# Masks of a windowed attention moved from their own matmuls into the unused contraction rows of the scores

**Trace summary.** How to read it: one execution, slowest core, us unless ns; L and a number is a source line. 1 busy time by engine, 2 the same in 40 slices (tenths; PEclk the granted TensorE clock), 3 DMA queues, 4 the chain that set the end, 5 groups by cost and what they waited for, 6 DMA issues and landing times.

```text
span 2463.7 us, 68315 instructions; the slowest of 8 cores (2459.9 to 2463.7 us)
## 1 busy us (share of the span) xinstructions
PE 2339.3 (95%) x20832; PEld 1420.0 (58%) x20832; DVE 1785.4 (72%) x4664; ACT 1326.3 (54%) x2279; POOL 1375.6 (56%) x1498
## 2 busy tenths in 40 slices
PE   3599999999999999999999999999999999999996
PEld 2256556656655665655655655665665566565563
DVE  1177777777777778777778777777777877877873
ACT  1155555556556555555555555555555655555552
POOL 2255565566556556556546556556555655655653
PEclk8799999999999999999999999999999999999998
DMA  9952655755655642333585243233233233233222
GB/s 152 160 86 67 119 96 88 124 98 92 118 100 95 117 90 60 76 90 64 148 223 146 67 90 74 62 90 80 57 86 90 60 76 90 63 73 90 62 65 66
DMA packets 360835, 231.01 MB, mean 94 GB/s; under 512 B 298400, under 2 KB 333728, under 8 KB 358688
## 3 DMA queue, kind: packets, MB, share of 16 engines
q1 hardware_dynamic: 325152, 192.05, 33.1%
q0 software_dynamic: 35328, 34.61, 11.5%
HBM read 157.38 MB, written 50.86 MB: 85 GB/s over the span
## 4 chain that ended last, share of the span: by engine, by line
PE 63%; DVE 14%; issue 11%; ACT 6%; DMA 3%; DVEq 1%; POOL 0%; ACTq 0%; POOLq 0%; SPq 0%
PE P L372 29%; PE P L363 13%; PE P L451 10%; DVE lf L751 4%; DMA Win<-w_in 3%; PE pb L418 2%; DVE tR L837 2%; DVE S L796 1%; DVE tR L838 1%; PE pms L441 1%; PE pb L428 1%; PE pb L419 1%; PE pb L429 1%; PE pc L378 1%; ACT tQ L588 1%
## 5 line engine op out<-in xcount | busy, mean ns | idle before, releaser
L372 PE MATMUL P<-Win,xT 128*128 128x512 bf16 (+1 forms) x4608 | 1017.1, 371 | 31.3 <-DMA Win<-w_in 31.1
L372 PEld LDWEIGHTS P<-Win,xT 128*128 128x128 bf16 x4608 | 428.9, 98 | 462.3 <-issue 50.0
L363 PE MATMUL P<-xT,Win 128*128 128x128 bf16 x8192 | 496.9, 221 | 29.2 <-DMA Win<-w_in 23.9
L363 PEld LDWEIGHTS P<-xT,Win 128*128 128x128 bf16 x8192 | 478.0, 99 | 59.3 <-issue 30.4
L451 PE MATMUL P<-Wout,OT 128*128 128x512 bf16 x2048 | 485.6, 381 | 3.9 <-DMA OT<-O_bf 3.9
L995 POOL TENSOR_TENSOR qa<-tR 128x256 bf16<-128x256 f32 x128 | 94.0, 735 | 526.3 <-DVE tR L835 526.2
L451 PEld LDWEIGHTS P<-Wout,OT 128*128 128x128 bf16 x2048 | 192.1, 98 | 218.4 <-issue 8.3
L854 DVE SCALAR_TENSOR_TENSOR O_bf<-pms,rden,gate_a 128x64 bf16<-128x64 f32 x1024 | 220.0, 276 | 64.4 <-DVE rden L848 64.2
L621 ACT ACTIVATE PTc<-pb 128x512 bf16<-128x512 f32 x256 | 152.5, 596 | 207.7 <-PE pb L429 200.9
L1013 POOL TENSOR_TENSOR xr<-xr,tY 128x1024 f32<-128x1024 f32 x64 | 150.5, 2352 | 177.3 <-DVE tY L861 177.3
L616 ACT ACTIVATE PTp<-pb 128x512 bf16<-128x512 f32 x240 | 142.4, 593 | 184.0 <-PE pb L419 184.0
(11 more groups left out here) (95 smaller groups left out, 3898.1 us busy)
## 6 DMA issues: line engine op xcount, KB each, us to landing
xt<-x SPq DMA_DIRECT2D x64, 512.0 KB, 4.1
xr<-x SPq DMA_DIRECT2D x64, 512.0 KB, 3.7
x<-xr SPq DMA_DIRECT2D x32, 512.0 KB, 4.1
out<-xr SPq DMA_DIRECT2D x32, 512.0 KB, 3.0
Win<-w_in POOLq DMA_DIRECT2D x12, 1024.0 KB, 22.6
w_in<-w_in POOLq DMA_DIRECT2D x12, 1024.0 KB, 15.0
Win<-w_in SPq DMA_DIRECT2D x12, 1024.0 KB, 10.6
Wout<-w_out POOLq DMA_DIRECT2D x2, 2048.0 KB, 18.8
```

Of the source, the lines that this page charges most:

```text
L363: ins = pe.matmul(bank[:, hh * 128:(hh + 1) * 128], lhsT=Wg[j][:, c, hh * 128:(hh + 1) * 128], rhs=xT[:, c, :], start=(c == 0), stop=(c == 7))
L372: ins = pe.matmul(bank[:, 0:w], lhsT=xT[:, c, :], rhs=Wg[j][:, c, :], start=(c == 0), stop=(c == 7))
```

**Timings so far.**

| | before |
|---|---|
| time, median (us) | 2468.66 |
| profiled execution (us), span of its slowest core | 2465.25, 2463.7 |
| TensorE busy: matmuls, weight loads | 95%, 58% of the span |
| VectorE, ScalarE, GpSimd busy | 72%, 54%, 56% |
| granted TensorE clock, eight cores | 0.980 to 0.987 of full speed |
| TensorE in the 40 slices, tenths busy | `3599999999999999999999999999999999999996` |
| chain that ended last | PE 63%, DVE 14%, issue 11%, ACT 6%, DMA 3% |

**Reference program.**

```python
def sliding_window_attention(q, k, v, sinks):   # 16 query heads, 2 key heads, 64 wide, blocks of 128
    ...
    s = jnp.einsum('bnqkgd,bnskd->bnkgqs', qb, kw).astype(jnp.float32) * ATT_SCALE   # kw: previous and own block
    diff = qpos - kpos
    band = (diff >= 0) & (diff < WINDOW)
    ...
    s = jnp.where(mask[None, :, None, None, :, :], s, NEG_INF)
    ...
    p = jax.nn.softmax(jnp.concatenate([s, sink], axis=-1), axis=-1)[..., :-1]
    o = jnp.einsum('bnkgqs,bnskd->bnqkgd', p.astype(v.dtype), vw)

def hybrid_layer(x, w_in, w_out, g_pre, g_post, lb, g_head, sinks):
    h = rms_norm(x, g_pre)
    proj = jnp.einsum('bsd,de->bse', h, w_in)
    ...
    o_h = hgrn2(q_h, f_h, i_h, lb)              # chunkwise gated recurrence, 8 heads of 128
    ...
    o_a = sliding_window_attention(q_a, k_a, v_a, sinks).astype(z_a.dtype) * jax.nn.silu(z_a)
    y = jnp.einsum('bse,ed->bsd', jnp.concatenate([o_h, o_a], axis=-1), w_out)
    return x + rms_norm(y, g_post)
```

**Patch.** The other 64 of the 128 contraction rows carry the mask. Beside the queries, `qa` keeps a constant diagonal of NEG for each half of 64 queries; beside the keys, `kTm` keeps constant zeros and ones that say which keys each query of a half must not see. One matmul of 64 query columns for four heads gives scores and mask together, so each unit has two matmuls of 256 columns in place of a mask and a score matmul of 512. `qa` and `qaT` have twice the columns, since each key head has its own rows. The keys are transposed into `kS`, and two DMAs copy them from there into `kTm`, into the own-block place and the previous-block place and for both halves at once. The rotation of the keys uses the tile `tR` of the queries' rotation in place of `tRk`.

```diff
+        qa = sb("qa", [128, 2, 8, 128], BF16)
+        qaT = sb("qaT", [128, 16, 128], BF16)
+        ka = sb("ka", [128, 128], BF16)
+        kS = sb("kS", [128, 128], BF16)
+        kTm = sb("kTm", [128, 2, 3, 2, 128], BF16)
...
+                for i in range(2):
+                    other = slice(64 - 64 * i, 128 - 64 * i)
+                    sp.dma_start(out=qa[:, i, :, other], in_=c_neg.rearrange("p (a r) -> p a r", a=8)).then_inc(s_const, 16)
+                    sp.dma_start(out=kTm[other, i].rearrange("p b h t -> p (b h t)"), in_=c_hide).then_inc(s_const, 16)
...
                         sp.wait_ge(s_q2, 3 * (n + 1))
                         after(sp, s_scc, 4 * n)
-                        sp.dma_start_transpose(out=qaT[:], in_=qa[:]).then_inc(s_qaT, 16)
-                        sp.dma_start_transpose(out=kT[n % 2][:], in_=ka[:, 0:256]).then_inc(s_kT, 16)
+                        if n == 0:
+                            sp.wait_ge(s_const, 16 * n_const)
+                        sp.dma_start_transpose(out=qaT[:], in_=qa[:].rearrange("p g j r -> p (g j r)")).then_inc(s_qaT, 16)
+                        after(sp, s_kT, 32 * n)
+                        sp.dma_start_transpose(out=kS[:], in_=ka[:]).then_inc(s_kS, 16)
                     if c is not None:
                         sp.wait_ge(s_Oh, 2 * (c + 1))
                         after(sp, s_Y, 2 * c)
                         sp.dma_start_transpose(out=OT[:, 0:8, :], in_=O_bf[:, 0:1024]).then_inc(s_OT[0], 16)
+                    if n is not None:
+                        sp.wait_ge(s_kS, 16 * (n + 1))
+                        for i in range(2):
+                            own = slice(64 * i, 64 * i + 64)
+                            sp.dma_start(out=kTm[own, i, n % 2:n % 2 + 2].rearrange("p b h t -> p (b h) t"),
+                                         in_=kS[own].unsqueeze(1).broadcast_to([64, 4, 128])).then_inc(s_kT, 16)
...
+                def att_scores(u, block):
+
+                    gg, jh = divmod(u, 2)
+                    for h in range(2):
+                        qs = slice(h * 64, (h + 1) * 64)
+                        ins = pe.matmul(pb[:].rearrange("p (a t) -> p a t", a=4)[:, :, qs], lhsT=kTm[:, gg, block, h, :],
+                                        rhs=qaT[:, 8 * gg + 4 * jh:8 * gg + 4 * jh + 4, qs], start=True, stop=True)
+                    return ins
...
                     if not first(g):
                         after(pe, s_PTc, 4 * g + u)
-                        pe.matmul(pb[:], lhsT=ident[:], rhs=mprev[:], start=True, stop=False)
-                        pe.matmul(pb[:], lhsT=kT[1 - g % 2][:, gg, :], rhs=qaT[:, 4 * jh:4 * jh + 4, :],
-                                  start=False, stop=True).then_inc(s_scp, 1)
+                        att_scores(u, 2 - 2 * (g % 2)).then_inc(s_scp, 1)
...
-                    pe.matmul(pb[:], lhsT=ident[:], rhs=mcur[:], start=True, stop=False)
-                    pe.matmul(pb[:], lhsT=kT[g % 2][:, gg, :], rhs=qaT[:, 4 * jh:4 * jh + 4, :],
-                              start=False, stop=True).then_inc(s_scc, 1)
+                    att_scores(u, 1).then_inc(s_scc, 1)
...
                     def part(i):
-                        return (tR[:, i * 256:i * 256 + w] if k < 2 else tRk[:, i, :]).rearrange("p (a c) -> p a c", a=nh)
-
-                    k_free = 3 * g + (-1, 1, 0)[k]
+                        return tR[:, i * 256:i * 256 + w].rearrange("p (a c) -> p a c", a=nh)
+
+                    k_free = 3 * g + k
...
                     pool.wait_ge(s_rab, 3 * g + k + 1)
-                    after(pool, s_qaT if k < 2 else s_kT, 16 * g)
+                    after(pool, s_qaT if k < 2 else s_kS, 16 * g)
...
+    cur = [t > h * 64 + s[:64] for h in range(2)]
+    prev = [t <= h * 64 + s[:64] for h in range(2)]
...
+        "c_neg": np.tile(np.tile(NEG * np.eye(64, dtype=np.float32), (2, 1)), (1, 8)).astype(bf),
+
+        "c_hide": np.concatenate(prev + cur + prev, axis=1).astype(np.float32).astype(bf),
```

More of the change, by code:

```diff
@@ L73, in build_program @@
     c_tribf = dt_in("c_tribf", [128, 128], BF16)
-    c_mprev = dt_in("c_mprev", [128, 512], BF16)
-    c_mcur = dt_in("c_mcur", [128, 512], BF16)
+    c_neg = dt_in("c_neg", [128, 512], BF16)
+    c_hide = dt_in("c_hide", [64, 768], BF16)
     c_m0 = dt_in("c_m0", [128, 512], BF16)
@@ L108, in build_program @@
         tR = sb("tR", [128, 1024], F32)
-        tRk = sb("tRk", [128, 4, 64], F32)
         kkT = sb("kkT", [128, 8, 128], BF16)
@@ L129, in build_program @@
         tribf = sb("tribf", [128, 128], BF16)
-        mprev = sb("mprev", [128, 512], BF16)
-        mcur = sb("mcur", [128, 512], BF16)
         m0 = sb("m0", [128, 512], BF16)
@@ L207, in build_program @@
         s_qaT = sem("qaT")
+        s_kS = sem("kS")
         s_kT = sem("kT")
@@ L245, in build_program @@
         s_yx = sem("yx")
-        n_const0, n_const = 2, 7
+        n_const0, n_const = 2, 9
         N_RECAST = len(GROUPS) + 4
@@ L289, in _ @@
                     sp.dma_start(out=t_[:], in_=c_).then_inc(s_const0, 16)
-                for t_, c_ in ((m0, c_m0), (lbt, lb_t), (tribf, c_tribf), (mprev, c_mprev), (mcur, c_mcur)):
+                for t_, c_ in ((m0, c_m0), (lbt, lb_t), (tribf, c_tribf)):
                     sp.dma_start(out=t_[:], in_=c_).then_inc(s_const, 16)
@@ L411, in keyvalues @@
                     ins.then_inc(s_K, 1)
+                def att_scores(u, block):
[5 more added lines that the diff above has]
+                    return ins
                 def att_prev(g, u):
-                    gg, jh = divmod(u, 2)
                     if not first(g):
                         after(pe, s_PTc, 4 * g + u)
-                        pe.matmul(pb[:], lhsT=ident[:], rhs=mprev[:], start=True, stop=False)
-                        pe.matmul(pb[:], lhsT=kT[1 - g % 2][:, gg, :], rhs=qaT[:, 4 * jh:4 * jh + 4, :],
-                                  start=False, stop=True).then_inc(s_scp, 1)
+                        att_scores(u, 2 - 2 * (g % 2)).then_inc(s_scp, 1)
                 def att_cur(g, u):
-                    gg, jh = divmod(u, 2)
                     if first(g):
@@ L486, in _ @@
                         pe.wait_ge(s_qaT, 16 * (c + 1))
-                        pe.wait_ge(s_kT, 16 * (c + 1))
+                        pe.wait_ge(s_kT, 32 * (c + 1))
                         att_prev(c, 0)
@@ L1025, in _ @@
                 pool.memset(A_bf[:], 0.0)
-                pool.memset(ka[:], 0.0)
                 pool.memset(nhalf[:], -0.5).then_inc(s_set, 1)
@@ L1032, in _ @@
                 FIRST_RECAST = 4
-                qav = qa[:].rearrange("p (j g t c) -> p j g t c", j=8, g=2, t=2)
-                kav = ka[:].rearrange("p (a r) -> p a r", a=2)[:, :, 0:64].rearrange("p a (t c) -> p a t c", t=2)
+                qav = [qa[:, i, :, 64 * i:64 * i + 64].rearrange("p j (t c) -> p j t c", t=2) for i in range(2)]
+                kav = ka[:].rearrange("p (a t c) -> p a t c", a=2, t=2)
                 for n, c, d in steps():
                     if n is not None:
-                        rotate(n, 0, qav[:, :, 0], 8)
+                        rotate(n, 0, qav[0], 8)
                     if n == 0:
@@ L1040, in _ @@
                     if n is not None:
-                        rotate(n, 1, qav[:, :, 1], 8)
+                        rotate(n, 1, qav[1], 8)
                     if n == 0:
@@ L1093, in host_consts @@
         "c_tribf": (s <= t).astype(np.float32).astype(bf),
-        "c_mprev": np.tile(np.where(s > t, 0.0, NEG), (1, 4)).astype(bf),
-        "c_mcur": np.tile(np.where(s <= t, 0.0, NEG), (1, 4)).astype(bf),
+        "c_neg": np.tile(np.tile(NEG * np.eye(64, dtype=np.float32), (2, 1)), (1, 8)).astype(bf),
+        "c_hide": np.concatenate(prev + cur + prev, axis=1).astype(np.float32).astype(bf),
         "c_m0": m0.astype(bf),
```

**Outcome.** The kernel now needs 1.1% less time.

The change makes the kernel 1.1% faster: the ratio to the kernel before is 0.989, with a 95% interval of 0.986 to 0.992. The kernel after took 2440.70 and 2441.91 us, the kernel before 2468.26 to 2468.66 us. The forecast was 2375 us with 2354 to 2410 us as its range.

The account below looks back on a forecast made before the run. The prediction took TensorE, busy 95% of the span, as the bound; 496 masks at 0.18 to 0.22 us save 89 to 109 us, less some 10 us for waits, giving 2375 us, range 2354 to 2410 us.

Parts of the forecast that it names:

- A mask costs TensorE 0.22 us, and a pair of half-width score matmuls with it gone 0.22 to 0.26 us: TensorE's scores: a mask and score pair costing 0.44 us becomes two 256-column matmuls, saving 0.18 to 0.22 us.
- All 496 masks lie on the path, 89 to 109 us: TensorE, ahead of both blocks' scores: removing 496 mask matmuls saves 0.18 to 0.22 us each, all on TensorE's line.
- Some 10 us for uncovered waits: Waits on exponentials and the outputs' scaling, uncovered by a shorter TensorE step, reduce the gain by some 10 us.
- The added transposes and copies land in time: Queries' and keys' transposes, even doubled and with a 4 us copy behind, fit the almost 19 us before their readers.
- VectorE's key rotation waits for GpSimd: VectorE's key rotation waits until GpSimd empties the shared tile; only small waits expected, with VectorE busy 72%.
- The strongest way to no gain: Shared rotation tile or longer transposes and copies make TensorE wait 1.7 us or more in 64 steps, ending at 2475 us.

**Why the prediction was wrong.**

**The main cause.** Attention goes in four units of four heads: TensorE writes a unit's scores, later multiplies by the values, and VectorE scales that output. In each step VectorE works almost without a pause from the first query rotation to the scaling of unit 0's output, and TensorE may not start unit 1's values until that is done. The run took 14.13 us in the kernel before (1436.67 to 1450.80) and 14.14 us after (1426.85 to 1440.99), with VectorE busy for 13.14 and 13.23 us of it, the third busy time in the rows. Kernel before (stretch, and the scaling that ends it), then after:

```profile
1436.67:1450.80 14.13, 13.94 (x143) 9.10 (x140) 13.14 (x37) 9.13 (x18) 8.97 (x11) 1.00 0.00 1
...
1449.94 0.86 DVE L854 SCALAR_TENSOR_TENSOR O_bf<-pms,rden,gate_a 128x64 bf16<-128x64 f32 x4 [0.24 <-DVE rden L848]
```

```profile
1426.85:1440.99 14.14, 13.39 (x143) 9.06 (x140) 13.23 (x37) 9.34 (x18) 8.95 (x11) 1.00 0.11 38
...
1440.13 0.86 DVE L870 SCALAR_TENSOR_TENSOR O_bf<-pms,rden,gate_a 128x64 bf16<-128x64 f32 x4 [0.24 <-DVE rden L864]
```

The start of unit 1's values, 30.0 us into a step of 36.6, didn't move. Six of the eight masks of a step stood ahead of it; with them gone TensorE only came to the same waits sooner. Two experiments on the kernel before show it outright: leaving out the 372 masks ahead of that moment brought 5.4 us, and leaving out the 124 behind it brought 26.4 us, as much as the whole change.

Point by point:

- **A mask costs TensorE 0.22 us, and a pair of half-width score matmuls with it gone 0.22 to 0.26 us: right.** The pair takes 0.21 us from start to next start. Where TensorE really runs without waiting, a mask left out returned 0.21 us.
- **All 496 masks lie on the path, 89 to 109 us: wrong, and this is the step that failed.** It was read from TensorE's 95% busy share and nine tenths in every slice. The share hides waits: a matmul's record lasts some 0.38 us for 512 columns that cost 0.22 from start to next start, so it covers a wait behind it. In one step of the kernel before TensorE was busy for 36.31 of 36.50 us, while the starts show 0.36 us of waiting ahead of unit 2's scores and 0.13 us ahead of unit 1's values (0.56 us from the start of unit 2's own-block mask, 1450.39, to the values, 1450.95, where 0.43 is the work of mask and scores; 0.66 us in the mean). The eight masks of a step are worth 1.72 us (0.215 each), and the step got shorter by 0.50 us: 1.2 us was given back as waiting at once. The Trainium skill, page "Perfetto Trace Analysis", section "Identifying the Most-Contended Engine", says that matmul busy time is not a good measure of how close a kernel is to roofline, because pipelined matmuls look smaller in the trace. This trace agrees on the measure, with 99% busy in a step that another engine sets, but not on the reason: its matmuls look longer, 0.38 us for 0.22.
- **Some 10 us for uncovered waits: wrong by a factor of seven.** 1.2 us in each of 61 steps is 73 us. That is the only term of the sum for waits, and it was an allowance without a row behind it. The profile of the kernel before had two signs of such waits: in the chain that ended last TensorE had 63%, not 95%, and its waits had a line that I passed over as small:

```profile
PEld pb L418 <- issue: 60.9, 111, 1.4
```

  That is the weight load for a mask, held up 111 times, 0.55 us each in the mean. The profile names no releaser for it; that the scores' bank was not yet free is my reading.
- **The added transposes and copies land in time: right.** The queries' transpose lands in 5.3 us where it took 4.2. With the masks left out and none of the added work the kernel took 2434.4 us, so all that was added costs about 5 us, and it costs them at the start, before the third tile's transposition, not in the steps. There GpSimd stands ahead of a weight load for 24.0 us in place of 15.9 and rotates the next queries 7.0 us later. Which of the added parts lengthens that was not tried.
- **VectorE's key rotation waits for GpSimd: not in the steady steps.** VectorE's run is as long as before (14.14 against 14.13 us).
- **The strongest way to no gain** was put on the added work. The right end (little gain) would have come of the untouched part: a hold by VectorE and ScalarE that was there already. Its 2475 us also doesn't follow from its terms, since 2468.7 less 109 plus 64 times 1.7 is 2468.5 us, and the low end of the range, 2354 us, lies below what the whole 109 us would give, 2360 us.

VectorE holds it, not ScalarE's order alone: when, in the changed kernel, ScalarE took unit 1's exponential, which TensorE waits for, ahead of a table load and a tanh, that wait fell from 39.5 to 3.3 us, TensorE's wait for VectorE rose from 19.0 to 73.2 us, and the kernel took 2435.7 us in place of 2441. And when VectorE's rotation of the queries was cut to an eighth, the changed kernel came down to 2375 to 2396 us, the kernel before only to 2446 to 2449, so that the same change was worth about 64 us in place of 27. A good part of what is missing from the forecast's 89 to 109 us stays hidden even then: ahead of unit 2's first scores TensorE still waits 0.5 us a step for ScalarE, some 31 us in 61 steps.

**What to carry to other kernels.**

Before work is taken off the engine with the highest busy share, look at where in the step it stands: measure the starts of its instructions against the nearest one that another engine releases, and count only what lies behind the last such point. Leaving the work out in one place at a time, on the kernel as it is, prices that in two runs. Where the chain of waits gives an engine 63% and its busy share says 95%, as here, look for the stretches in which the chain leaves that engine. And a small wait that repeats in the steps says that the engine already arrives early there: work taken off ahead of it only makes the wait longer.

**What the runs showed of the hardware that was not expected.**

- Two matmuls of 256 columns, reading four runs of 64 columns each and writing PSUM in the same pattern, cost as much as one of 512: 0.21 us for the pair.
- The queries' transpose with twice the columns occupies SyncE's queue for 3.13 us in the step shown (2.75 to 6.47 us in others) in place of 1.24, yet lands in 5.3 us in place of 4.2 in the median.
